# Two token halves under one stationary block: the up projection of a decoder layer's MLP with its matmuls in another order

## The chip, the cores and the metric

The kernel runs on one core of a Trainium2 chip. The metric is the device time of one launch in microseconds, as the median of several runs. TensorE multiplies, ScalarE (ACT) and VectorE (DVE) do the elementwise work, GpSimd (POOL) a little of it, and SyncE (SP) issues most of the transfers. TensorE's products land in eight PSUM banks of 128 x 512 float32; the kernel calls two neighbouring banks a `pair`.

## What is computed

One residual layer over 1024 tokens of width 1024: a mixer (an RG-LRU group and a differential-attention group), then an MLP with 4096 hidden features. The change lies in the MLP:

```python
hm = rms_norm(x, norm_mlp_pre[l])
act = jnp.square(jax.nn.relu(jnp.einsum("btd,df->btf", hm, w_up[l])))
x = x + rms_norm(jnp.einsum("btf,fd->btd", act, w_down[l]), norm_mlp_post[l])
```

## The kernel before, in words

Every float32 operand is split into a high part and a low part of a faster format, and every product is made of three matmuls, high by high, high by low and low by high (`mm3`, lines 295 to 299). Names ending in `h` and `l` are these parts: `yh`, `yl` the normalized activations with features on partitions, `wh[s]`, `wl[s]` a piece of weights in slot s, `wdh`, `wdl` the pieces of the down projection, `xh`, `xl` the squared activations of the MLP. ACT makes a high part by a copy (`hi`, line 693), DVE the low part by a subtraction (`lo`, line 1014). SP loads the next raw piece into a slot as soon as `w_lo` says that the low part of the slot's last piece is there.

The 4096 hidden features are worked off in 16 groups of 256. A group g has two blocks of 128 features, `cc` 0 and 1. `up` makes for each block 128 features x 1024 tokens in `pair[cc]`: the stationary operand is a 128 x 128 block of `wh[cc]` or `wl[cc]`, the moving one 512 tokens of `yh` or `yl`. The eight blocks k of the input width are summed in PSUM. The 1024 tokens are two halves `hf` of 512, one bank each. A generator, `feature_piece`, runs `feature_bank` for one half after the other: 24 matmuls into the bank of half 0, then 24 into the bank of half 1. The last matmul of each half adds one to `up_done`.

`down(g)` (line 639) multiplies the squared activations of group g by the down weights for eight token tiles t: 12 matmuls into `pair[2 + t % 2]` for each tile, six into each of its two banks.

TensorE's order is written out by hand: up(g+1), down(g), up(g+2), down(g+1) and so on, 96 matmuls each. Group 0's own up projection is made elsewhere (lines 663 to 671); `up` makes groups 1 to 15.

ACT and DVE follow in orders of their own, written out as well.

- ACT, for each group (`act_group`, line 962): for cc 0 and then 1, for each half, relu out of PSUM (line 956, waits for `up_done`) and its square into `xh` (line 959); after both halves of a cc, the high part of the next up piece into the slot that this cc has used (line 693). Then, once down(g-1) is through, the two high parts of the down weights.
- DVE, for each group (`act_group`, line 1343): for each half of each cc, the exact square in float32 (line 1329) and the low part `xl` (line 1333); after both halves of a cc, the low part `wl[cc]` of the next up piece (line 1014). The last group, 15, has no next up piece. Then `sums(g-1)` (line 1336): for each tile t of down(g-1), one addition of its pair to the running sum `yacc` (line 1341), which adds one to `y_added`. Then the two low parts of the down weights.

From tile 2 on, and in all but the first down for tiles 0 and 1 too, TensorE's first matmul of a tile waits until DVE has added the tile that used the same pair two tiles earlier:

```python
elif t >= 2:
    pe.wait_ge(y_added, 8 * g + t - 1)
```

So tile 2 of a down waits for the addition of its tile 0, and in DVE's order that addition stands behind everything that DVE does for the up projection that has just ended.

Of the kernel before, what the change touches and what calls it, by code (L numbers as in the profile page):

```python
# [26 lines left out]
KC = D // P  # L27
TT = T // P
HALF = 512
# [37 lines left out]
def build(nc, x, weights, gate_weights, columns, lam_rows, post_gains, rope, constants, y_spill, out):  # L67
    with ExitStack() as ctx:
# [12 lines left out]
        def sb(name, shape, dt, offset):  # L81
            return nc.alloc_sbuf_tensor_at(name, shape, dt, offset=offset)
# [7 lines left out]
        yh = sb("yh", [P, KC, T], F32R, at_y)  # L90
        yl = sb("yl", [P, KC, T], F32R, at_y + 32 * KB)
# [14 lines left out]
        wh = [sb(f"wh{s}", [P, D], F32R, at_w + (8 + 4 * s) * KB) for s in range(2)]  # L106
        wl = [sb(f"wl{s}", [P, D], F32R, at_w + (16 + 4 * s) * KB) for s in range(2)]
# [62 lines left out]
        pair = [ctx.enter_context(nc.psum_tensor(f"pair{j}", [P, 2 * HALF], F32)) for j in range(4)]  # L170
# [9 lines left out]
        def sem(name):  # L180
            return ctx.enter_context(nc.semaphore(name))
# [96 lines left out]
        up_done = sem("up_done")  # L278
# [16 lines left out]
        def mm3(pe, o, a_hi, a_lo, b_hi, b_lo, first, last):  # L295

            pe.matmul(o, a_hi, b_hi, start=first, stop=False)  # L297
            pe.matmul(o, a_hi, b_lo, start=False, stop=False)  # L298
            return pe.matmul(o, a_lo, b_hi, start=False, stop=last)  # L299
# [38 lines left out]
        def pieces_of(t):  # L338
            return t[:, :].rearrange("p (k c) -> p k c", c=P)
# [66 lines left out]
        def _(pe):  # L406
# [6 lines left out]
            def feature_bank(slot, o, rh, rl, hf, split_from=None):  # L413

                tok = slice(HALF * hf, HALF * hf + HALF)
                for k in range(KC):
                    if split_from is not None:
                        pe.wait_ge(tr_lo, split_from + k + 1)
                    mm = mm3(pe, o, pieces_of(wh[slot])[:, k, :], pieces_of(wl[slot])[:, k, :],
                             rh[:, k, tok], rl[:, k, tok], k == 0, k == KC - 1)  # L420
                return mm

            def feature_piece(slot, out_pair, rh, rl):
                for hf in range(2):
                    yield feature_bank(slot, out_pair[:, HALF * hf:HALF * hf + HALF], rh, rl, hf)
# [29 lines left out]
            with pe.Fori(0, LC) as c:  # L455
                for s in range(2):
# [5 lines left out]
                    for hf in range(2):  # L462
                        if s == 0 and hf == 1:
                            pe.wait_ge(tr_lo, 2 * KC)
                        mm = feature_bank(s, pair[s][:, HALF * hf:HALF * hf + HALF], xh, xl, hf)
# [4 lines left out]
                for g in range(2):  # L470
                    for hf in range(2):
                        tok = slice(HALF * hf, HALF * hf + HALF)
                        mm = mm3(pe, pair[2 + g][:, tok], gwh[:, g, :], gwl[:, g, :], xch[:, tok],
                                 xcl[:, tok], True, True)
# [154 lines left out]
            def up(g2):  # L629

                for cc in range(2):
                    pe.wait_ge(w_lo, 2 * g2 + (P_UP - 2) + cc + 1)
                    for mm in feature_piece(cc, pair[cc], yh, yl):
                        mm.then_inc(up_done, 1)

            def up_waits(g2):
                pe.wait_ge(relu_done, 2 * g2)
# [34 lines left out]

            up_waits(2)
            up(2)
            down(0, 0, P_UP + 6)
            with pe.Fori(0, (GROUPS - 2) // 2) as i:
                for par in range(2):
                    g = 2 * i + par + 1
                    up_waits(2 * g + 2)
                    up(2 * g + 2)  # L680
                    down(g, 1 - par, 4 * g + P_UP + 6)
# [793 lines left out]
```

## Time and profile before

| | us |
|---|---|
| median of the runs (3 of them) | 1337.86 |
| lowest and highest | 1331.24, 1340.15 |
| span of the profiled execution, first to last instruction | 1334.5 |
| TensorE busy in that span | 1245.5 |
| VectorE busy | 685.2 |
| ScalarE busy | 420.6 |
| a whole up projection of one group (96 matmuls) | 21.76 |
| a whole down projection of one group (96 matmuls) | 21.81 |

The profile page gives the span of the profiled execution and no second time for it. The MLP's groups fill the stretch from 628 to about 1282 us of the span. A matmul's row in the trace lasts longer than the distance to the next one, since matmuls are pipelined; the distance from start to start is the pace.

### The profile page before, as it was taken

How to read it: one execution, taken by the hardware profiler on the slowest of the kernel's cores; microseconds unless marked ns; L12 is line 12 of the kernel's file. 1: busy time of each engine (PE TensorE's matmuls, PEld its weight loads, DVE VectorE, ACT ScalarE, POOL GpSimd, SP SyncE). 2: the span in 40 equal slices, each digit the busy share in tenths (PEclk: the TensorE clock that was granted, in tenths of full speed). 3: DMA queues.
4: the chain of work that ended last, by engine and by line, in shares of the span. 5: the costliest groups of instructions: out<-in, count | busy, mean ns of one | idle time of the engine just before them, and what ended most of it. 6: DMA issues, size and time to landing. Idle time of an engine off the chain costs nothing.

```text
span 1334.5 us, 14048 instructions
## 1 busy us (share of the span) xinstructions
PE 1245.5 (93%) x5408; PEld 1017.1 (76%) x5408; DVE 685.2 (51%) x868; ACT 420.6 (32%) x674; POOL 61.1 (5%) x37
## 2 busy tenths in 40 slices
PE   4999799999999999968999999999999999999982
PEld 3887688767788778756888888888888888888872
DVE  6565745644746572565444444444434544444347
ACT  6335613233534433644221112111221122112212
POOL 0000000000002000231000000000000000000006
PEclk9999899975966699988999999999999999999996
DMA  5111233310100014231111101110111011111003
GB/s 198 48 42 51 96 126 95 96 46 16 45 20 1 0 37 154 80 117 43 61 57 54 48 31 63 47 47 31 63 47 47 31 63 47 47 48 46 31 16 126
DMA packets 21935, 78.83 MB, mean 59 GB/s; under 512 B 2784, under 2 KB 2912, under 8 KB 21776
## 3 DMA queue, kind: packets, MB, share of 16 engines
q1 hardware_dynamic: 17360, 63.45, 13.9%
q0 software_dynamic: 2720, 10.68, 2.3%
q10 hardware_dynamic: 1824, 4.29, 1.4%
q8 instruction: 20, 0.33, 0.1%
q14 instruction: 11, 0.09, 0.0%
HBM read 67.92 MB, written 6.29 MB: 56 GB/s over the span
## 4 chain that ended last, share of the span: by engine, by line
PE 79%; DVE 9%; ACT 4%; issue 3%; DMA 3%; ACTq 1%; POOLq 0%; POOL 0%; DVEq 0%; SPq 0%
PE pair L297 26%; PE pair L298 24%; PE pair L299 24%; PE pair L533 2%; DMA q_rot<-q_sb 2%; PE pair L520 1%; DVE wl L1014 1%; DVE xl L1053 1%; ACT wh L693 1%; DVE q_sb L1162 1%; DVE q_rot L1160 1%; PE pair L560 1%; DMA x_sb<-x 1%; DMA yacc<-x 1%; DVE yacc L1381 1%
## 5 line engine op out<-in xcount | busy, mean ns | idle before, releaser
L1341 DVE TENSOR_TENSOR yacc<-yacc,pair 128x1024 f32<-128x1024 f32 x120 | 146.4, 1220 | 143.4 <-PE pair L299 143.4
L297 PE MATMUL pair<-yh,wh 128*128 128x512 f32 x512 | 201.7, 394 | 16.0 <-DVE wl L1014 16.0
L297 PE MATMUL pair<-wdh,xh 128*128 128x512 f32 x512 | 200.2, 391 | 3.6 <-issue 3.6
L298 PE MATMUL pair<-yl,wh 128*128 128x512 f32 x512 | 201.2, 393 | 0.0
L299 PE MATMUL pair<-yh,wl 128*128 128x512 f32 x512 | 201.0, 393 | 0.0
L298 PE MATMUL pair<-wdl,xh 128*128 128x512 f32 x512 | 200.1, 391 | 0.0
L299 PE MATMUL pair<-wdh,xl 128*128 128x512 f32 x512 | 199.8, 390 | 0.0
L1329 DVE TENSOR_TENSOR relu<-relu 128x512 f32<-128x512 f32 x64 | 44.3, 692 | 217.6 <-ACT xh L959 217.6
L693 ACT ACTIVATE wdh<-raw 128x1024 fp32r<-128x1024 f32 x32 | 32.3, 1053 | 300.7 <-PE pair L299 294.8
L297 PEld LDWEIGHTS pair<-yh,wh 128*128 128x128 f32 x512 | 97.4, 190 | 37.1 <-DVE wl L1014 12.4
L1014 DVE TENSOR_TENSOR wl<-raw,wh 128x1024 fp32r<-128x1024 f32 x72 | 91.0, 1266 | 60.9 <-ACT wh L693 60.9
L297 PEld LDWEIGHTS pair<-wdh,xh 128*128 128x128 f32 x512 | 96.4, 188 | 24.5 <-issue 4.0
L299 PEld LDWEIGHTS pair<-yh,wl 128*128 128x128 f32 x512 | 97.3, 190 | 20.5
L298 PEld LDWEIGHTS pair<-yl,wh 128*128 128x128 f32 x512 | 97.4, 190 | 20.3
L299 PEld LDWEIGHTS pair<-wdh,xl 128*128 128x128 f32 x512 | 96.5, 189 | 20.4
L298 PEld LDWEIGHTS pair<-wdl,xh 128*128 128x128 f32 x512 | 96.5, 188 | 20.0
L956 ACT ACTIVATE relu<-pair 128x512 f32<-128x512 f32 x64 | 38.3, 598 | 230.3 <-PE pair L299 230.3
L297 PE MATMUL pair<-xh,wh 128*128 128x512 f32 x256 | 100.3, 392 | 2.7 <-DVE wl L1014 2.6
L299 PE MATMUL pair<-xh,wl 128*128 128x512 f32 x256 | 100.3, 392 | 0.0
L298 PE MATMUL pair<-xl,wh 128*128 128x512 f32 x256 | 100.3, 392 | 0.0
L297 PE MATMUL pair<-wh,xh 128*128 128x512 f32 x192 | 78.0, 406 | 13.1 <-DVE wl L1014 10.6
L693 ACT ACTIVATE wh<-raw 128x1024 fp32r<-128x1024 f32 x72 | 75.4, 1050 | 41.3 <-PE pair L299 41.1
(190 smaller groups left out, 1747.4 us busy)
## 6 DMA issues: line engine op xcount, KB each, us to landing
raw<-weights SPq DMA_DIRECT2D x104, 512.0 KB, 3.3
x_sb<-x SPq DMA_DIRECT2D x4, 1024.0 KB, 10.3
q_rot<-q_sb ACTq DMA_DIRECT2D x32, 128.0 KB, 2.3
out<-h_sb SPq DMA_DIRECT2D x8, 512.0 KB, 2.6
y_spill<-gel POOLq DMA_DIRECT2D x4, 512.0 KB, 3.1
lru_raw<-y_spill POOLq DMA_DIRECT2D x1, 2048.0 KB, 8.4
x_a<-x POOLq DMA_DIRECT2D x4, 512.0 KB, 5.3
yacc<-x POOLq DMA_DIRECT2D x1, 2048.0 KB, 9.3
```

The costliest lines, as they stand in the source:

```text
L297: pe.matmul(o, a_hi, b_hi, start=first, stop=False)
L298: pe.matmul(o, a_hi, b_lo, start=False, stop=False)
L299: return pe.matmul(o, a_lo, b_hi, start=False, stop=last)
L520: mm = pe.matmul(score_bank(s, m)[:, P * i:P * i + P], ident_r[:, :], mask_r[:, :], start=False, stop=True)
L533: mm = pe.transpose(bank(w_banks[g % 3])[:, P * (kb - 4 * b):P * (kb - 4 * b) + P], probs[:, s % 2, 0, P * kb:P * kb + P], ident[:, :])
L560: mm = pe.matmul(head_sums[:, col:col + 1], o_sq[:, j % 2, P * i:P * i + P], ones[:, 0:1], start=True, stop=True)
L693: act.activation(dst, raw[s][:, :], ACT.Copy).then_inc(w_hi, 1)
L956: act.activation(relu[:, slot, :], bank(2 * cc + hf), ACT.Relu).then_inc(relu_done, 1)
L1014: dve.tensor_tensor(dst, raw[s][:, :], src_hi.bitcast(F32), ALU.subtract).then_inc(w_lo, 1)
L1053: dve.scalar_tensor_tensor(dst_l[:, k, cols_], bank(b), cols[:, gain0 + k:gain0 + k + 1], dst_h[:, k, cols_].bitcast(F32), ALU.mult, ALU.s ...
L1329: dve.tensor_tensor(relu[:, slot, :], relu[:, slot, :], relu[:, slot, :], ALU.mult).then_inc(relu_sq, 1)
L1341: dve.tensor_tensor(y, y, pair[2 + t % 2][:, :], ALU.add).then_inc(y_added, 1)
```

## The change

In `up`, the call of `feature_piece` is replaced by a loop that is written out. For each block k and for each of the three products, the same stationary block is used for the tokens of half 0 and then for those of half 1, so the two banks of `pair[cc]` are written in turn. The number of matmuls, their shapes and their sum in each bank are the same. The matmul that ends half 0 is now the last but one of the 48 of its cc, where it was the 24th. `up_done` is added to in the same order, half 0 and then half 1. Group 0's up projection keeps its order.

```diff
                 for cc in range(2):
                     pe.wait_ge(w_lo, 2 * g2 + (P_UP - 2) + cc + 1)
-                    for mm in feature_piece(cc, pair[cc], yh, yl):
-                        mm.then_inc(up_done, 1)
+                    for k in range(KC):
+                        for w_part, y_part in ((wh, yh), (wh, yl), (wl, yh)):
+                            for hf in range(2):
+                                tok = slice(HALF * hf, HALF * hf + HALF)
+                                mm = pe.matmul(pair[cc][:, tok], pieces_of(w_part[cc])[:, k, :], y_part[:, k, tok],
+                                               start=k == 0 and w_part is wh and y_part is yh,
+                                               stop=k == KC - 1 and w_part is wl)
+                                if k == KC - 1 and w_part is wl:
+                                    mm.then_inc(up_done, 1)
```

TensorE's row where up of group 1 begins, before (a name such as `wh_70` is slot 0 of `wh`, `wl_72` slot 0 of `wl`; moving operand first, then the stationary one):

```order
L297 MATMUL pair<-yh,wh_70 128x512 [waits w_lo,relu_done]
L298 MATMUL pair<-yl,wh_70 128x512
L299 MATMUL pair<-yh,wl_72 128x512
L297 MATMUL pair<-yh,wh_70 128x512
L298 MATMUL pair<-yl,wh_70 128x512
```

The same place in the changed kernel:

```order
L637 MATMUL pair<-yh,wh_70 128x512 [waits w_lo,relu_done]
L637 MATMUL pair<-yh,wh_70 128x512
L637 MATMUL pair<-yl,wh_70 128x512 x2
L637 MATMUL pair<-yh,wl_72 128x512 x2
L637 MATMUL pair<-yh,wh_70 128x512 x2
```

Each product of the three now stands twice in a row, once for each half; the waits at the start are the same.

VectorE's row for one group in the loop, from its unit of cc 1, half 0, to the first additions, before:

```order
L1329 TENSOR_TENSOR relu<-relu 128x512 [waits act_hi]
L1333 TENSOR_TENSOR xl<-relu,xh 128x512 [waits relu_sq]
L1328 REGISTER_ALU
L1329 TENSOR_TENSOR relu<-relu 128x512 [waits act_hi]
L1333 TENSOR_TENSOR xl<-relu,xh 128x512 [waits relu_sq]
L1013 REGISTER_ALU
L1014 TENSOR_TENSOR wl_73<-raw_69,wh_71 128x1024 [waits w_hi]
L1339 ISA
L1341 TENSOR_TENSOR yacc_52<-yacc_52,pair 128x1024 [waits down_done]
```

And in the changed kernel (its line numbers are 7 higher here):

```order
L1336 TENSOR_TENSOR relu<-relu 128x512 [waits act_hi]
L1340 TENSOR_TENSOR xl<-relu,xh 128x512 [waits relu_sq]
L1335 REGISTER_ALU
L1336 TENSOR_TENSOR relu<-relu 128x512 [waits act_hi]
L1340 TENSOR_TENSOR xl<-relu,xh 128x512 [waits relu_sq]
L1020 REGISTER_ALU
L1021 TENSOR_TENSOR wl_73<-raw_69,wh_71 128x1024 [waits w_hi]
L1346 ISA
L1348 TENSOR_TENSOR yacc_52<-yacc_52,pair 128x1024 [waits down_done]
```

Nothing moved on VectorE: the two units, the low part of the next piece and the additions stand in the same order, and ScalarE's order is the same as well.

## Rows read from the trace of the kernel before

**Rows 1.** The page's first lines: busy time, share of the span, instructions.

```profile
span 1334.5 us, 14048 instructions
PE 1245.5 (93%) x5408; PEld 1017.1 (76%) x5408; DVE 685.2 (51%) x868; ACT 420.6 (32%) x674; POOL 61.1 (5%) x37
```

**Rows 2.** Busy us by stretch: PE, PEld, DVE, ACT, POOL; clock; DMA share; GB/s.

```profile
912.11:933.92 21.81, 21.81 (x98) 18.02 (x96) 10.98 (x10) 2.18 (x3) 0.00 (x0) 1.00 0.07 24
933.92:955.68 21.76, 21.76 (x98) 18.02 (x96) 8.78 (x10) 6.65 (x9) 0.00 (x0) 1.00 0.22 72
560.83:566.00 5.17, 5.17 (x23) 4.29 (x24) 1.23 (x1) 3.89 (x10) 0.00 (x0) 1.00 0.27 101
1287.00:1290.35 3.35, 3.35 (x10) 2.59 (x9) 0.00 (x0) 0.00 (x0) 0.00 (x0) 0.50 0.42 157
```

**Rows 3.** Timeline, end of an up, start of a down: start us, us, engine, line, operation.

```profile
911.43 0.39 PE L297 MATMUL pair<-yh,wh 128*128 128x512 f32 x1
911.43 0.19 PEld L298 LDWEIGHTS pair<-yl,wh 128*128 128x128 f32 x1
911.66 0.39 PE L298 MATMUL pair<-yl,wh 128*128 128x512 f32 x1
...
911.88 0.39 PE L299 MATMUL pair<-yh,wl 128*128 128x512 f32 x1
...
912.11 0.39 PE L297 MATMUL pair<-wdh,xh 128*128 128x512 f32 x1
```

**Rows 4.** Timeline of ScalarE at the same place: the units of cc 1.

```profile
906.87 0.60 ACT L956 ACTIVATE relu<-pair 128x512 f32<-128x512 f32 x1 [3.23 <-PE pair L299]
...
912.31 0.60 ACT L956 ACTIVATE relu<-pair 128x512 f32<-128x512 f32 x1 [4.18 <-PE pair L299]
912.94 0.63 ACT L959 ACTIVATE xh<-relu 128x512 fp32r<-128x512 f32 x1
913.48 1.05 ACT L693 ACTIVATE wh<-raw 128x1024 fp32r<-128x1024 f32 x1
```

**Rows 5.** Timeline of VectorE over the same stretch.

```profile
913.61 0.69 DVE L1329 TENSOR_TENSOR relu<-relu 128x512 f32<-128x512 f32 x1 [4.02 <-ACT xh L959]
914.33 0.69 DVE L1333 TENSOR_TENSOR xl<-relu,xh 128x512 fp32r<-128x512 f32 x1
914.94 1.22 DVE L1014 TENSOR_TENSOR wl<-raw,wh 128x1024 fp32r<-128x1024 f32 x1
916.08 1.21 DVE L1341 TENSOR_TENSOR yacc<-yacc,pair 128x1024 f32<-128x1024 f32 x1
```

**Rows 6.** Timeline of TensorE where tile 2 of that down begins.

```profile
917.34 0.19 PEld L297 LDWEIGHTS pair<-wdh,xh 128*128 128x128 f32 x1
...
917.79 0.40 PE L298 MATMUL pair<-wdl,xh 128*128 128x512 f32 x1
```

**Rows 7.** Timeline, an earlier stage: TensorE restarts after waiting for VectorE.

```profile
551.76 1.21 DVE L1014 TENSOR_TENSOR wl<-raw,wh 128x1024 fp32r<-128x1024 f32 x1
...
553.02 0.19 PEld L297 LDWEIGHTS pair<-wh,xh 128*128 128x128 f32 x1 [1.05 <-DVE wl L1014]
553.02 0.50 PE L297 MATMUL pair<-wh,xh 128*128 128x512 f32 x1 [0.63 <-DVE wl L1014]
...
553.36 0.40 PE L298 MATMUL pair<-wl,xh 128*128 128x512 f32 x1
```

**Rows 8.** Timeline of VectorE: first addition after the last up (group 15).

```profile
1263.56 1.22 DVE L1341 TENSOR_TENSOR yacc<-yacc,pair 128x1024 f32<-128x1024 f32 x1
```

**Rows 9.** Timeline of TensorE: restarts after two longer waits, and the pace then.

```profile
560.83 0.50 PE L297 MATMUL pair<-wh,xh 128*128 128x512 f32 x1 [2.05 <-DVE wl L1014]
...
1286.21 0.47 PE L297 MATMUL pair<-wdh,xh 128*128 128x512 f32 x1 [3.65 <-issue]
...
1289.49 0.63 PE L297 MATMUL pair<-wdh,xh 128*128 128x512 f32 x1
1289.92 0.63 PE L298 MATMUL pair<-wdl,xh 128*128 128x512 f32 x1
```

## The prediction

> **What bounds the kernel now.** The page's first lines come first: TensorE is busy for 1245.5 of 1334.5 us [rows 1]. The split by stretch shows that in the MLP this means no hole at all: an up takes 21.76 us and a down 21.81, TensorE is busy throughout, and the granted clock is 1.00, the higher of its two levels, 2.4 GHz [rows 2]. 21.76 us over 96 matmuls is a pace of 0.2267 us. So a change to this stage can act in two ways only: it changes that pace, or it makes TensorE wait where it does not wait now. The timelines of the three engines at the end of an up are read for both.
>
> **What the change does to the pace: nothing.** No matmul is added or removed. Two things could change the pace: a stationary block that stands twice in a row, and a bank that changes at every matmul. Both occur before. L297 and L298 use the same block of `wh`; L298 starts 0.23 us after L297, and the weight load recorded between them has L298's own name [rows 3]. L299, which needs a new block, follows after 0.22, and the first matmul of the down, with a new block and a new bank, after 0.23 [rows 3]. Over the whole kernel there are as many loads as matmuls, 5408 each [rows 1], although many neighbours share a block. I take 0 ns for both.
>
> The Trainium skill (TensorE: Matmul & The Clock Gate, "Step-by-step") says that decoupled loads let a kernel load a block once and use it for many matmuls. The trace does not agree for this program: it has one load for each matmul. By the page the changed kernel would drop loads, which is the first rival below.
>
> **What the change does to the ends of the halves.** Half 0 of a cc now ends with the 47th of 48 matmuls, where it was the 24th. The relu of half 0 therefore cannot begin before the whole cc is nearly through, and both units of a cc arrive together. For cc 0 that is in the middle of an up: the whole chain below, 48 x 0.2267 = 10.88 us earlier, ends near 906.4, before the units of cc 1 begin, and nobody waits for it. For cc 1 the chain is at the end of the up, and VectorE's additions for the down stand behind it. Worked out for the up that ends at 912.11:
>
> - ScalarE. The relu after the last matmul starts 0.43 us after that matmul (911.88 to 912.31) [rows 3, 4]. The last but one starts at 911.66, so the relu of half 0 starts at 912.09; it was 906.87. Its square follows 0.63 later, 912.72, and the next operation 0.54 after that (912.94 to 913.48) [rows 4]: relu of half 1 at 913.26, its square at 913.89, the copy to `wh` at 914.43, ending after 1.05 at 915.48.
> - VectorE. A unit begins 0.67 after its square (912.94 to 913.61) and its second step 0.72 later; the next operation starts 0.61 after that and the first addition 1.14 after the `wl` step [rows 4, 5]. So the unit of half 0 is at 913.39 and 914.11; the unit of half 1 at 914.72 (its square ends at 914.52) and 915.44; `wl` at 916.05 (its copy ends at 915.48); the addition of tile 0 at 917.19, ending after 1.21 at 918.40. Before it began at 916.08 and ended at 917.29 [rows 5]. It is 1.11 us later, almost the length of one more unit, since that unit used to be done five microseconds earlier.
> - TensorE. The weight load of tile 2 stood at 917.34, 0.05 us after the addition ended, and its second matmul at 917.79 [rows 6]. That wait was met just in time, so there is no slack. What a restart costs is seen elsewhere: VectorE ended at 552.97, the load started at 553.02 and the second matmul at 553.36, 0.39 us after VectorE [rows 7]. From 918.40 that gives 918.79 in place of 917.79: **1.00 us of stall in each down**.
>
> The trace does not show VectorE going from `xl` to another unit. The step lies between the 0.61 that `xl` to `wl` takes and the 0.72 that a dependent step takes [rows 5]. I take 0.61, because the next unit uses another slot; with 0.72 the stall is 1.11. On the low side, the order of the five VectorE operations is fixed and each has its measured distance, so I see nothing that would make it less than about 0.95. A stall of less than nothing is excluded, since no operation of the chain moves forward.
>
> **Who waits behind it.** Everything later on TensorE moves by the stall. VectorE catches up: the second addition ends near 919.55, and tile 3 starts at 918.56 + 12 x 0.2267 = 921.28. The next up needs the relus, done by 913.9, at 933.92 or later; the low part of its weights, done by 917.3, at the same time; `down(g)` needs the squared activations after 955.68 [rows 2]. SP's next raw pieces start 1.1 us later than before in either slot, and ScalarE asks for them only after the down. All these have over 15 us of cover.
>
> **The sum.** The chain contains a `wl` step for groups 1 to 14, so 14 downs (0 to 13) stall. After the last up there is no `wl` step: VectorE would reach the addition at 916.05 on the scale above and end at 917.26, 0.08 before the load at 917.34, about as tight as before. Its row now stands at 1263.56 [rows 8]; it would move by about a microsecond and hold nobody. So 14 x 1.00 = 14.0 us (13.3 at 0.95, 15.5 at 1.11). The span goes from 1334.5 to 1348.5. The median of the runs stands 3.4 us above the span, so the forecast is 1337.9 + 14.0 = **1351.9 us**, 1.05% slower.
>
> **The rivals.**
>
> *The loads are shared and the pace pays for the stall* (not slower). At half the clock the distance between matmuls is 0.43 us [rows 9], 0.215 at full clock if nothing but the columns counted, against 0.2267 now. That is 11.7 ns for whatever the load adds. The 15 changed ups have 1440 matmuls. If the 720 that repeat a block lost it, 8.4 us come back: 1343.5. If all lost it, 16.8: 1335.1. The kernel is no slower from 14.0 / 1440 = 9.7 ns per matmul on. Against it stand the rows above, where a repeated block has its own load and the same pace. Chance 0.07.
>
> *The stall is hidden* (no change). If VectorE had 1.1 us to spare before tile 2, the time would stay at 1337.9. Against it: the load came 0.05 us after the addition's end in a down that took 21.81 where the up took 21.76. Chance 0.09; it also covers a forecast of the order on VectorE that is wrong.
>
> *The stalls bring the clock down* (much slower). After the wait of 3.65 us before the last down [rows 9] the clock is 0.50, the 1.2 GHz level, for 1287.00 to 1290.35 [rows 2]; 3.35 us at half pace lose 1.7. Fourteen times 1.0 + 1.7 give 37.8 and 1375.7 us. Against it: after a wait of 2.05 us [rows 9] the clock stays at 1.00 for the 5.17 us that follow [rows 2], and a stall here is shorter. The Trainium skill (the same page, "A second HAM failure mode: psum-queue depth-cycling") names a kernel that cycles through PSUM banks, pauses often for moments and loses its clock again and again; this kernel would be one such. In these rows short waits alone did not do it. Chance 0.04.
>
> *A second tile stalls as well*, at up to the same price (1366): VectorE would have to run later than worked out by more than 1.7 us. Chance 0.02.
>
> **How the numbers follow.** The forecast has 0.78. Its size leaves 1351 to 1353.5, and the runs shown scatter from 6.6 below their median to 2.3 above it. About 1% is what a measurement of this kernel can tell from no change, which puts the border at 1351.3, in the middle of the forecast. I give 0.48 of the 0.78 to slower, since the stall's unknown step only adds. With the clock and the second tile, slower has 0.54; the rest of the forecast, the hidden stall and nearly all of the shared loads give same 0.44; faster keeps 0.02. The range runs from 1343 (half of the loads shared, or a low scatter of the forecast) to 1358.
>
> **What would show it.** TensorE's waits would list the first matmul of the down waiting for VectorE's `yacc`, 14 times at about a microsecond of start-to-start loss, all at tile 2. Downs 0 to 13 would take 22.8 us, the last two as before, ups 21.76 still. ScalarE's relus would stand in pairs 1.17 us apart. The clock would stay at 1.00 in the MLP. A pace other than 0.2267 in the ups, fewer loads than matmuls, or no row of such waits would make the prediction wrong.

## The result, and the profile after

The changed kernel takes 1347.98 us in the median of its runs (1345.44 to 1355.28), the kernel before, beside it, 1334.55 (1329.83 to 1340.15). The two medians are 13.4 us apart. The ratio is 1.012, with a 95% interval from 1.007 to 1.0171, which is about 16 us, between 9 and 23: it is slower. The ratios, here and below, compare the fast runs alone and are not quotients of the medians. The forecast was 1351.9 us, within 1343 to 1358, and slower.

The whole loss lies where it was looked for. These are the stretches from the first matmul of down(0) to the first of down(14), 14 downs and 14 ups, of the kernel before and then of the changed one (columns as in [rows 2]: stretch, us, busy us with number of PE, PEld, DVE, ACT and POOL, clock, DMA share, GB/s):

```profile
650.79:1260.64 609.85, 609.85 (x2689) 504.48 (x2688) 275.52 (x279) 122.76 (x167) 0.00 (x0) 1.00 0.14 47
```

```profile
649.68:1273.62 623.94, 613.70 (x2690) 503.42 (x2689) 271.58 (x279) 119.62 (x168) 0.00 (x0) 1.00 0.15 46
```

623.94 less 609.85 is 14.09 us, or 1.006 for each of 14 downs. This difference, from one trace of each kernel, is the closest figure for the loss: it leaves out what lies ahead of the MLP, which scatters. The profiled span grew by 12.9 only (1334.5 to 1347.4), because in that execution the MLP's first down happened to begin 1.1 us earlier (649.68 against 650.79); what lies ahead of it is the same program in both but for the up of group 1. TensorE, which had no hole here, now has 10.2 us of them. The waits of TensorE from 632 us to the last down (who waited for whom: us in all, times, longest) have one entry, and none in the kernel before:

```profile
PE pair L297 <- DVE yacc L1348: 10.2, 14, 0.7
```

One down and the up after it, which answer to [rows 2]:

```profile
827.95:850.78 22.83, 22.10 (x98) 17.94 (x97) 12.18 (x12) 3.27 (x5) 0.00 (x0) 1.00 0.07 23
850.78:872.54 21.76, 21.76 (x98) 18.02 (x97) 7.31 (x8) 5.34 (x8) 0.00 (x0) 1.00 0.23 72
```

The down has grown from 21.81 to 22.83 us, the up is what it was, to the hundredth, and the clock is at its higher level. The number of weight loads is 5408, as before.

The chain in that down, whose first matmul starts at 827.95 (timelines of ScalarE, VectorE and TensorE; they answer to [rows 4 to 6]):

```profile
827.92 0.60 ACT L963 ACTIVATE relu<-pair 128x512 f32<-128x512 f32 x1 [7.44 <-PE pair L637]
828.55 0.63 ACT L966 ACTIVATE xh<-relu 128x512 fp32r<-128x512 f32 x1
829.09 0.58 ACT L963 ACTIVATE relu<-pair 128x512 f32<-128x512 f32 x1
829.70 0.63 ACT L966 ACTIVATE xh<-relu 128x512 fp32r<-128x512 f32 x1
830.24 1.04 ACT L700 ACTIVATE wh<-raw 128x1024 fp32r<-128x1024 f32 x1
```

```profile
829.22 0.69 DVE L1336 TENSOR_TENSOR relu<-relu 128x512 f32<-128x512 f32 x1 [6.92 <-ACT xh L966]
829.94 0.69 DVE L1340 TENSOR_TENSOR xl<-relu,xh 128x512 fp32r<-128x512 f32 x1
830.55 0.68 DVE L1336 TENSOR_TENSOR relu<-relu 128x512 f32<-128x512 f32 x1
831.27 0.69 DVE L1340 TENSOR_TENSOR xl<-relu,xh 128x512 fp32r<-128x512 f32 x1
831.88 1.22 DVE L1021 TENSOR_TENSOR wl<-raw,wh 128x1024 fp32r<-128x1024 f32 x1
833.01 2.34 DVE L1348 TENSOR_TENSOR yacc<-yacc,pair 128x1024 f32<-128x1024 f32 x2
```

```profile
833.16 0.39 PE L299 MATMUL pair<-wdh,xl 128*128 128x512 f32 x1
...
834.28 0.19 PEld L297 LDWEIGHTS pair<-wdh,xh 128*128 128x128 f32 x1 [1.15 <-DVE yacc L1348]
834.28 0.50 PE L297 MATMUL pair<-wdh,xh 128*128 128x512 f32 x1 [0.73 <-DVE yacc L1348]
...
834.62 0.40 PE L298 MATMUL pair<-wdl,xh 128*128 128x512 f32 x1
```

The two relus stand 1.17 us apart, where they were 5.44 apart. VectorE does two units in a row, then `wl`, then the addition of tile 0, at 5.06 us after the down's first matmul; before it was at 3.97 (916.08 less 912.11, [rows 3, 5]). TensorE's last matmul of tile 1 and the second of tile 2 are 1.46 us apart (833.16 to 834.62), where two steps of the pace are 0.45: 1.01 us lost. The waits' own figure, 0.73, is smaller: it counts from the end of a matmul's row, which lasts 0.39 us where the next one usually starts after 0.23, and it leaves out that the second matmul after the restart comes 0.34 us after the first (834.28 to 834.62). So the loss is read from start to start.

### The profile page after: what moved, and what is told of

It is laid out like the page before. It is cut to its first block, busy times and chain, and to the rows that moved or that the text cites. A ratio compares the mean times of both kernels' runs of the same rounds, so it can differ in the third digit from the quotient of the medians.

```text
span 1347.4 us, 14048 instructions
## 1 busy us (share of the span) xinstructions
PE 1249.6 (93%) x5408; PEld 1016.8 (75%) x5408; DVE 680.3 (50%) x868; ACT 417.4 (31%) x674; POOL 61.0 (5%) x37
## 4 chain that ended last, share of the span: by engine, by line
PE 72%; DVE 13%; ACT 5%; issue 4%; DMA 3%; ACTq 1%; POOLq 0%; POOL 0%; DVEq 0%; SPq 0%
PE pair L637 24%; PE pair L297 15%; PE pair L299 14%; PE pair L298 14%; DVE wl L1021 2%; PE pair L533 2%; DMA q_rot<-q_sb 2%; DVE relu L1336 2%; PE pair L520 1%; DVE yacc L1348 1%; ACT wh L700 1%; DVE xl L1060 1%; DVE q_sb L1169 1%; DVE q_rot L1167 1%; ACT xh L966 1%
## 5 line engine op out<-in xcount | busy, mean ns | idle before, releaser
L297 PE MATMUL pair<-wdh,xh 128*128 128x512 f32 x512 | 201.5, 394 | 13.9 <-DVE yacc L1348 10.2
L637 PE MATMUL pair<-yh,wh 128*128 128x512 f32 x480 | 148.8, 391 | 4.0 <-DVE wl L1021 4.0
L637 PE MATMUL pair<-yl,wh 128*128 128x512 f32 x480 | 148.7, 391 | 0.0
L637 PE MATMUL pair<-yh,wl 128*128 128x512 f32 x480 | 148.4, 390 | 0.0
L637 PEld LDWEIGHTS pair<-yh,wh 128*128 128x128 f32 x480 | 90.5, 189 | 23.2 <-issue 4.4
L637 PEld LDWEIGHTS pair<-yh,wl 128*128 128x128 f32 x480 | 90.7, 189 | 19.0
L637 PEld LDWEIGHTS pair<-yl,wh 128*128 128x128 f32 x480 | 90.7, 189 | 18.9
```

Source lines behind the costliest of these rows:

```text
L637: mm = pe.matmul(pair[cc][:, tok], pieces_of(w_part[cc])[:, k, :], y_part[:, k, tok], start=k == 0 and w_part is wh and y_part is yh, stop ...
```

## The experiments

Three things changed together: the banks take turns, a block stands twice in a row, and half 0 ends late. The theory is that only the third costs time, and only through the addition of tile 0. The rivals: the turns themselves cost; a short delay is hidden; the stalls bring the clock down.

**Late without turns.** The old order, with the report on half 0 moved to the 47th matmul of each 48 (`e1_late_signal`):

```diff
-                    for mm in feature_piece(cc, pair[cc], yh, yl):
-                        mm.then_inc(up_done, 1)
+                    feature_bank(cc, pair[cc][:, 0:HALF], yh, yl, 0)
+                    tok = slice(HALF, 2 * HALF)
+                    for k in range(KC):
+                        for w_part, y_part in ((wh, yh), (wh, yl), (wl, yh)):
+                            mm = pe.matmul(pair[cc][:, tok], pieces_of(w_part[cc])[:, k, :], y_part[:, k, tok],
+                                           start=k == 0 and w_part is wh and y_part is yh,
+                                           stop=k == KC - 1 and w_part is wl)
+                            if k == KC - 1 and y_part is yl or k == KC - 1 and w_part is wl:
+                                mm.then_inc(up_done, 1)
```

> The order of the matmuls of the kernel before (24 into one bank, then 24 into the other), but half 0 is reported to ScalarE only by the 47th matmul of the 48. Theory (the late half is the whole cost): as slow as the changed kernel, about 13 to 14 us above the kernel before; downs 0 to 13 take 22.8 us, with 14 waits of TensorE for the addition of tile 0; ups take 21.76. Rival (the alternating banks, or the block used twice in a row, cost the time): no slower than before, downs of 21.8 us.

Measured: 1348.0 us, the kernel before 1331.56 beside it, ratio 1.0108 (1.0036 to 1.0181). An up and a down of it, and its waits:

```profile
672.21:693.97 21.76, 21.76 (x97) 18.03 (x96) 7.31 (x8) 5.34 (x8) 0.00 (x0) 1.00 0.23 73
693.97:716.76 22.79, 22.06 (x98) 17.95 (x96) 12.18 (x12) 3.28 (x5) 0.00 (x0) 1.00 0.07 24
```

```profile
PE pair L297 <- DVE yacc L1348: 10.3, 14, 0.7
```

No bank takes turns and no order of matmuls is changed, yet the down and the 14 waits are those of the changed kernel. The medians are 16.4 us apart, a little over the 13 to 14 expected; the stretch from down(0) to down(14) takes 623.69 us against 609.85, 13.8 more. The lateness of half 0 is enough for the whole loss.

**Turns without lateness.** The halves take turns for four of the eight blocks, then each is finished in a row (`e2_half_alternating`):

```diff
-                    for k in range(KC):
-                        for w_part, y_part in ((wh, yh), (wh, yl), (wl, yh)):
-                            for hf in range(2):
+                    order = [(k, n, hf) for k in range(KC // 2) for n in range(3) for hf in range(2)]
+                    order += [(k, n, hf) for hf in range(2) for k in range(KC // 2, KC) for n in range(3)]
+                    products = ((wh, yh), (wh, yl), (wl, yh))
+                    for k, n, hf in order:
...
```

> The halves take turns for the first four blocks k only; then half 0 is finished with 12 matmuls in a row and half 1 with 12. Half 0 ends 12 x 0.2267 = 2.72 us before half 1. Theory: its relu and its unit on VectorE are through before those of half 1 begin, so the time is that of the kernel before (within 1 us in the profile), no waits of TensorE in the downs, ups of 21.76 us. Rival (taking turns costs by itself): half of the loss stays, 6 to 7 us, and the ups or the downs are longer.

Measured: 1331.98 us, ratio 0.9992 (0.9951 to 1.0033). The up, then the down:

```profile
671.84:693.60 21.76, 21.76 (x97) 18.02 (x96) 8.59 (x10) 6.65 (x9) 0.00 (x0) 1.00 0.20 73
```

```profile
693.60:715.41 21.81, 21.81 (x98) 18.02 (x96) 11.17 (x11) 2.18 (x3) 0.00 (x0) 1.00 0.07 25
```

Half of the turns, and nothing of the loss. The pace is the same 21.76 / 96. Together with the first run and with the changed kernel's own ups, where the halves take turns throughout at the same 21.76 us, this settles it: taking turns neither costs nor saves anything here.

**How late is too late.** Turns for seven blocks, then three matmuls for each half (`e5_last_block`; as above, with `KC - 1` in place of `KC // 2`):

> The halves take turns for seven of the eight blocks k; the last block is done for half 0 (3 matmuls) and then for half 1 (3). Half 0 ends 0.68 us before half 1, in place of 0.23 in the changed kernel and 2.72 with half of the blocks. Theory: ScalarE's pair begins 0.45 us earlier, so does the whole chain, and the stall shrinks from 1.00 to 0.54 us: downs 0 to 13 of about 22.35 us, some 7.6 us above the kernel before, with 14 waits left. Rival (the loss comes with the taking of turns): downs of 22.8 as in the changed kernel, or nearly.

A single run gave 1334.48 us, which says little in a scatter of this size; the profile tells it. One down, and the waits:

```profile
685.38:707.72 22.34, 22.06 (x98) 17.94 (x96) 12.18 (x12) 2.82 (x5) 0.00 (x0) 1.00 0.07 25
```

```profile
PE pair L297 <- DVE yacc L1349: 3.9, 14, 0.3
```

The 14 downs take 22.33 to 22.37 us; 22.35 was worked out. The stretch from down(0) to down(14) takes 617.74 us, 7.9 more than before, where 7.6 were expected. So the stall follows the end of half 0 step for step: 1.0 us with 0.23 us between the halves' ends, 0.54 with 0.68, none with 2.72.

**The other end of the chain.** The changed kernel, with VectorE's addition of tile 0 ahead of `wl` of cc 1 (`e3_add_first`):

```diff
                     act_unit(g, par, cc, 0)
                     act_unit(g, par, cc, 1)
+                    if up_next and cc == 1:
+                        sums(g - 1, range(1))
                     if up_next:
                         lo(wl[cc][:, :], wh[cc][:, :], cc, 4 * g + P_UP + 2 + cc + 1)
...
-                    sums(g - 1)
+                    sums(g - 1, range(1, TT))
```

> The changed kernel with one step moved on VectorE: the addition of tile 0 of the down stands ahead of the low part of the next weights of cc 1, not behind it. Theory: the addition starts at 3.94 us after the down's first matmul in place of 5.07 and ends at 5.15; the load of tile 2 stands at 5.23, so no stall is left: downs of 21.8 us, the time of the kernel before, 13 to 14 us under the changed kernel. Rival (the banks or ScalarE's pairs of relus hold TensorE): the loss stays.

Measured: 1335.55 us, ratio 1.0021 (0.9985 to 1.0056). VectorE in the down that begins at 687.05, and that down:

```profile
690.37 0.69 DVE L1340 TENSOR_TENSOR xl<-relu,xh 128x512 fp32r<-128x512 f32 x1
690.98 1.22 DVE L1348 TENSOR_TENSOR yacc<-yacc,pair 128x1024 f32<-128x1024 f32 x1
692.11 1.22 DVE L1021 TENSOR_TENSOR wl<-raw,wh 128x1024 fp32r<-128x1024 f32 x1
```

```profile
687.05:708.81 21.76, 21.76 (x98) 18.02 (x96) 12.18 (x12) 3.27 (x5) 0.00 (x0) 1.00 0.07 25
```

The addition starts 3.93 us into the down and the stall is gone, with TensorE's new order untouched; the stretch from down(0) to down(14) takes 609.27 us. The down is even 0.05 us shorter than in the kernel before: so TensorE already waited for that addition there, by 0.02 to 0.05 us in a down (21.78 to 21.81 against 21.76), too little for the profile to list.

**The delay alone.** TensorE as before; VectorE does `wl` of cc 1 twice in groups 1 to 14 (`e4_before_delay`):

```diff
...
+                    if up_next and cc == 1:
+                        dve.wait_ge(w_hi, 4 * g + P_UP + 2 + cc + 1)
+                        dve.tensor_tensor(wl[cc][:, :], raw[cc][:, :], wh[cc][:, :].bitcast(F32), ALU.subtract).then_inc(delayed, 1)
+                        dve.wait_ge(delayed, g)
                     if up_next:
                         lo(wl[cc][:, :], wh[cc][:, :], cc, 4 * g + P_UP + 2 + cc + 1)
```

> The kernel before, TensorE's order untouched; VectorE does the low part of the next weights of cc 1 twice in groups 1 to 14, the second after the first is through (1.25 us, with the same result). Theory: the addition of tile 0 ends 1.25 us later, there is no slack, so each of 14 downs loses about 1.14 us (1.25 less the 0.1 by which a restart is cheaper than a run-on): 15 to 17 us above the kernel before, downs of 22.9 us, clock 1.00. Rival (a delay of about one us is hidden): within 3 us of the kernel before. Rival (short stalls bring the clock down): over 30 us.

Measured: 1348.38 us, ratio 1.0101 (1.0028 to 1.0175). One down:

```profile
694.36:717.31 22.95, 22.05 (x98) 17.94 (x96) 12.12 (x11) 2.18 (x3) 0.00 (x0) 1.00 0.08 24
```

A delay of 1.25 us costs 1.14 in this down (22.95 against 21.81), as worked out: nothing hides it, and the clock holds. In the median the runs lie 16.8 us above the kernel before, by the ratio some 13.5; the stretch from down(0) to down(14) takes 626.03 us, 16.2 more.

**Both delays.** The changed kernel with the doubled step (`e6_after_delay`, the same edit):

> The changed kernel with the doubled step on VectorE (1.25 us more ahead of the addition of tile 0 in groups 1 to 14). Theory: the delays add up, 1.00 + 1.25 us, downs of 24.05 us, 14 x 2.25 = 31 us above the kernel before; the clock stays at 1.00, since a wait of 2.05 us before the MLP did not lower it. Rival (stalls of this length, again and again, bring the clock down): matmuls at 0.43 us in the downs, 50 us or more.

Measured: 1384.05 us against 1332.24, ratio 1.0391 (1.0322 to 1.046): 51.8 us, and 31 were expected. The delays do add up, as one down of it shows; but most downs look like the other line:

```profile
694.91:720.61 25.70, 23.71 (x97) 19.07 (x96) 13.40 (x13) 3.27 (x5) 0.00 (x0) 0.93 0.06 21
789.82:813.87 24.05, 22.06 (x98) 17.94 (x97) 13.40 (x13) 3.27 (x5) 0.00 (x0) 1.00 0.06 22
```

24.05 us is the figure that was worked out; 3 of the 14 downs take it or 0.04 more. The other 11 take 25.63 to 25.71, at a mean clock below 1. In the down of the first line TensorE restarts at full pace, and 1.1 us later, from 703.59 on, its matmuls start 0.42 to 0.43 us apart:

```profile
702.50 0.50 PE L298 MATMUL pair<-wdh,xh 128*128 128x512 f32 x1 [1.99 <-DVE yacc L1349]
...
703.59 0.63 PE L299 MATMUL pair<-wdl,xh 128*128 128x512 f32 x1
704.01 0.63 PE L300 MATMUL pair<-wdh,xl 128*128 128x512 f32 x1
704.44 0.63 PE L298 MATMUL pair<-wdh,xh 128*128 128x512 f32 x1
```

```profile
703.59:706.58 2.99, 2.99 (x9) 2.31 (x8) 0.00 (x0) 0.00 (x0) 0.00 (x0) 0.50 0.15 59
```

11 x (25.66 - 21.80) + 3 x (24.06 - 21.80) is 49.2 us (21.80 is the mean down of the kernel before), the loss but for the scatter. The theory of the delays held, and its part on the clock fell: the rival it was set against came true in 11 of these 14 downs.

**A version that is faster than both.** The order of TensorE before; the addition of tile 0 ahead of `wl` as above; and the last group's down weights in the slots of `wh` and `wl`, which are free by then, so that they are made while down(14) runs (`e7_both_waits`):

```diff
+                            d_hi, d_lo = (wh[cc], wl[cc]) if last else (wdh[:, cc, :], wdl[:, cc, :])
...
+                    if not up_next:
+                        w = (up_done, 4 * g + 2 * cc + 2)
+                    dst = wdh[:, cc, :] if up_next else wh[cc][:, :]
+                    hi(None, dst, (*w, cc, 32 * g + 16 * (P_UP // 2 + 2 + late // 2)))
...
-            sums(GROUPS - 2)
-            down_lo(GROUPS - 1, False)
+            sums(GROUPS - 2, range(2))
+            for cc in range(2):
+                lo(wl[cc][:, :], wh[cc][:, :], cc, 4 * (GROUPS - 1) + P_UP + 2 + cc + 1)
+                sums(GROUPS - 2, range(2 + cc, 3 + cc))
+            sums(GROUPS - 2, range(4, TT))
```

> TensorE's order of the kernel before. On VectorE the addition of tile 0 stands ahead of the low part of the next weights; and the last group's down weights go into the slots of wh and wl, which are free by then, while down(14) runs, so that the last down need not wait for them. Theory: downs 0 to 13 lose the 0.03 to 0.05 us that they stand above the ups (0.6 us in all), the wait of 3.65 us before the last down goes, and with it the 1.7 us of matmuls at half clock behind it: 4 to 6 us below the kernel before, 0.3 to 0.45%. Rival (the last down is held by something else, the additions or the squared activations): the wait stays in part and the time is that of the kernel before.

Measured: 1326.0 us against 1332.24, ratio 0.9942 (0.9913 to 0.9971). Down(14) and the last down:

```profile
1261.02:1282.78 21.76, 21.76 (x97) 18.02 (x96) 12.21 (x11) 3.13 (x4) 0.00 (x0) 1.00 0.08 24
1282.78:1305.00 22.22, 21.92 (x97) 17.83 (x95) 15.20 (x21) 7.09 (x14) 5.75 (x2) 1.00 0.10 39
```

The last down follows at once and at full clock; in the kernel before it waited for 3.65 us and then ran for 3.35 at half clock [rows 2, 9]. TensorE has no wait left from 632 us to its end. The medians are 6.2 us apart, where 4 to 6 were expected; from the first matmul of down(0) to the end of the span it is 6.1 (651.74 to 1329.3, before 650.79 to 1334.5). The two edits were not run apart; the stretch from down(0) to down(14) gives 0.6 of it, 609.28 us against 609.85.

## Why the prediction was right, point by point

- **The pace.** Nothing was expected of the turns and of the block used twice, and nothing came: 21.76 us for 96 matmuls and 5408 loads in the changed kernel, and the same ups in `e2_half_alternating`. The rival of shared loads falls; what the Trainium skill says of loading once (TensorE: Matmul & The Clock Gate, "Step-by-step") is not what this program does, in either order.
- **The chain.** Worked out as 1.11 us later for the addition of tile 0, measured 1.09 (5.06 against 3.97 into the down). The step from one unit on VectorE to the next, which the trace before did not show, is 0.61 us (829.94 to 830.55), the value taken. `e1_late_signal` makes the same chain by lateness alone, `e3_add_first` cuts it behind the units, and the loss goes.
- **No slack.** The wait of tile 2 was the point on which the sum hung. It was read as met just in time; `e3_add_first` shows that it already held TensorE by up to 0.05 us. `e4_before_delay` shows by itself that there was nothing to spare: 1.14 of 1.25 us are passed on, and the rest is the step after a restart, 0.34 us from the load to the second matmul in place of 0.45 [rows 6, 7].
- **14 times 1.00.** The two stretches give 14.09 us, 14.0 were worked out. The last up, without `wl`, adds no wait, as said: the waits are 14.
- **The absolute time** was 3.9 us too high. The term that was off is the base: the kernel before was taken as 3.4 us above its span, by three runs with a median of 1337.86; with a fourth run it is 1334.55. In the changed kernel's profiled run the time lies 1.85 us above the span (1349.25 and 1347.4). The difference itself was forecast at 14.0; it is 13.4 between the medians and 14.09 in the traces. So the border of 1351.3 between slower and no change, drawn on that base at about 1%, lay too high: the measured 1347.98 is below it, yet the interval of the ratio, half a percent either way, is clear of no change.
- **The clock.** It held, as said, in the changed kernel at 1.00 us of stall, and in `e4_before_delay` at 1.14. But the reason given was luck. It rested on one wait of 2.05 us after which the clock stayed at 1.00 [rows 2, 9]. The same wait stands in the changed kernel's trace, and there the clock falls:

```profile
558.36 0.52 PE L297 MATMUL pair<-wh,xh 128*128 128x512 f32 x1 [2.02 <-DVE wl L1021]
```

```profile
558.71:562.11 3.40, 3.40 (x10) 2.66 (x9) 0.00 (x0) 3.40 (x9) 0.00 (x0) 0.50 0.53 154
```

With 2.25 us of stall (`e6_after_delay`) the clock fell in 11 of 14 downs, and the 31 us forecast for that run, on the same reason, were 20 too low. What the Trainium skill says of a clock lost again and again (the same page, "A second HAM failure mode: psum-queue depth-cycling"), which was weighed there, agrees with those 11 downs. In the 56 stalls of 0.54 to 1.14 us (14 each in the changed kernel, `e1_late_signal`, `e4_before_delay` and `e5_last_block`) the clock stayed at 1.00.

What stays open is which stalls between 1.14 and 2.25 us bring the clock down, and what decides it from one down to the next.

## What to carry to other kernels

Before an order of matmuls is changed, look at what each semaphore on them reports and how much later it comes: a half that ends 5 us later brings its followers' work to the moment at which others queue behind them in order. The price is read by laying the followers' measured distances behind the new end, up to the first wait that had no slack. And a wait that the profile does not list may still be one: a row that stands 0.05 us after its releaser has nothing to spare.

## What the runs showed of the hardware that was not expected

- Fourteen stalls of 1.0 us cost 14 us, fourteen of 2.25 us cost about 50: in 11 of the 14 downs the granted clock went to 0.50 for some 3 us after the restart, and those downs lost another 1.6 us each (25.66 against 24.06).
- The length of a wait alone does not decide it. The wait of about 2.05 us before the MLP, the same in all nine traces (2.02 to 2.08 us), was followed by a granted clock of 0.50 in six of them and of 1.00 in three: the kernel before, `e2_half_alternating` and `e7_both_waits`. The wait of 3.65 us ahead of the last down was followed by a clock of 0.50 in seven of the eight traces that have it, the kernel before among them [rows 2, 9]; in `e4_before_delay`, at the same place, the clock stayed at 1.00:

```profile
1301.24 0.47 PE L298 MATMUL pair<-wdh,xh 128*128 128x512 f32 x1 [3.65 <-issue]
```

```profile
1301.40:1305.40 4.00, 4.00 (x18) 3.29 (x18) 0.45 (x1) 0.00 (x0) 0.00 (x0) 1.00 0.38 131
```
